# Recurrence scan: the output y summed by features instead of by tokens

## The chip, the cores and the metric

One core of one Trainium2 chip runs the whole program in one launch. The metric is device microseconds of one execution; lower is better. Three timed runs of the kernel before and one profiled execution are at hand.

## The reference

Two residual blocks work on 512 tokens of 1024 features with a context of 256 tokens. The first block has two layers: neighbourhood attention and a mixture of experts, then a bidirectional RWKV-7 recurrence and a second mixture of experts. The second block has two hybrid layers. The change touches the recurrence alone. Cut to what matters, with 16 heads of 64 features:

```python
def _rwkv_step(S, inp):                      # S: one 64 x 64 state for each head
    r, w, kk, kka, kt, v = inp
    sk = jnp.einsum('bhij,bhj->bhi', S, kk)
    S = S * w[:, :, None, :] - sk[..., None] * kka[:, :, None, :] + v[..., None] * kt[:, :, None, :]
    return S, jnp.einsum('bhij,bhj->bhi', S, r)          # y of this token

# forward and backward over the context, then over the latent tokens from the context's states
S_f, y_f = _rwkv_scan(S0[0], (r, w[0], kk, kk * a[0], kt[0], v), False)
S_b, y_b = _rwkv_scan(S0[1], (r, w[1], kk, kk * a[1], kt[1], v), True)

def readout(y, r, kt, v, g, dtype):          # y = y_f + y_b
    mu = jnp.mean(y, axis=-1, keepdims=True)             # over the 64 features of a head
    var = jnp.mean(jnp.square(y - mu), axis=-1, keepdims=True)
    yn = ((y - mu) * lax.rsqrt(var + RW_GN_EPS)).reshape(B, T, -1) * ln_g + ln_b
    bonus = jnp.sum(jnp.sum(r[None] * kt * r_k, axis=-1, keepdims=True), axis=0) * v
    return ((yn + bonus.reshape(B, T, -1)).astype(dtype) * g) @ w_o
```

The readout of the context is not needed in this layer, so y is summed for the 512 latent tokens only.

## The kernel before

The program is a list of stages, each written out by hand for the five queues: TensorE, ScalarE, VectorE, GpSimd, and SyncE for DMAs. Every queue runs in order. Semaphores count finished instructions, and a wait names an event, as `P.dve.at('y', q)`. Eight PSUM banks of 128 x 512 floats are handed out in rotation by `P.banks.take`; the next taker of a bank waits for the events that emptied it. A bank taken with `hold` is left out of the rotation until it is released.

**The scan (`rw_scan`, L2481).** The recurrence is worked in chunks of 128 tokens. There are 24 items, q = 0 to 23: six chunks in order, two directions, two groups of eight heads. Items 0 to 7 are the context, where only the state is needed; items 8 to 23 are latent (`lat(q)`). For one item, with G the masked products of features (`gram`), Z a triangular inverse, V the values by tokens, St the state and fm features by features:

- `gram(q)`: products of features on TensorE for each head into a bank of its own; VectorE multiplies by a mask into G (`main`).
- `x` (L2585): G's first part times values, plus features times state. ScalarE copies it to XU[:, 0].
- `v` (L2601): the values' part of the new state (label V,tm).
- `y` (L2585, latent items): G's second part times values (V,GG or V,b), plus features times state (St,fm or St,b). The output has tokens on partitions and 64 features of a head on columns. Even and odd heads lie in two banks, which are held.
- `u` (L2608): Z times x; ScalarE copies it to XU[:, 1].
- `s` (L2617): its part of the new state (XU,tm); VectorE adds it to St and scales it. In items 20 to 23 there is no new state.
- U products (L2624): G's last part times U, added to y, heads 0 to 3 behind `s`, heads 4 to 7 in `w`. Then VectorE copies or adds the two banks to the token-ordered y, `acc[:, chunk]`, in two instructions with a strided output (L2752).
- `level(q, 0..3)`: q5, z5, q6, z6 join blocks of the inverse of the next item: 32 x 32 and 64 x 64 products on TensorE, evicted by ScalarE to Q, T and Z. Each step waits for the eviction of the one before. Ahead of them ScalarE's `blocks` puts diagonal blocks into T and Z, which GpSimd has set to zero.
- `solve(u)`: VectorE solves triangular rows, two instructions a row, for chunks still to come; they end in iteration 13.

`rw_scan_order` (L2436) sets the order for all queues: in iteration q first `blocks` and `gram` of q + 1, then x, v, y of q, then q5(q+1), u, z5(q+1), s with the first half of the U products, q6(q+1), w with the second half, z6(q+1). VectorE's rows stand between these, three, three, three and two. A matmul on 32-bit floats shows as two weight loads and two matmul records. In labels, b, GG, fm, TZ and tm are the same buffers for items of different parity: b is memory lent by the weight ring.

**The readout (`Reader`, L2336).** For a chunk c it takes the steps mean, var, scale, mix and turn. Mean: VectorE sums y by heads (L2377), scales the sum and subtracts it, and ScalarE squares the result. Var: VectorE sums the squares, GpSimd raises to the power -1/2. Scale and mix are elementwise work on VectorE. Turn: TensorE transposes the chunk for the product with w_o, eight blocks of 128 x 128 (`pe_turns`, L266, label ident,mx), four into each of two banks. In iterations 20 to 23 one such step stands after each of u, s, w and the end, in the order of `READ` (L2332), for chunks 1, 2 and 3. In iteration 20 these are mean 1, var 1, mean 2, var 2. Chunk 0 is complete only after item 23; it is read in `rw_readout` (L2852), where TensorE meanwhile does the output products of chunks 1 and 2.

Of the kernel before, what the change touches and what calls it, by code (L numbers as in the profile page):

```python
# [12 lines left out]
AX = mybir.AxisListType.X  # L13
# [2322 lines left out]
class Reader:  # L2336
# [16 lines left out]

    def pe(self, e, what, c):
        if what == 'turn':
            e.wait_ge(*self.P.dve.at('readout', c))
            for half in range(2):
                pe_turns(self.P, e, ('rw_oT', c, half), [self.y[:, c, (4 * half + j) * 128:(4 * half + j + 1) * 128] for j in range(4)],
                         (self.P.act if half else self.P.dve, 'rw_oT', c, half))
# [12 lines left out]
    def dve(self, e, what, c):  # L2372
        P, y, hv, b16 = self.P, self.y[:, c, :], self.hv, self.b16
        m, r = self.st[:, c, 0, :], self.st[:, c, 1, :]
        if what == 'mean':
            e.wait_ge(*P.dve.at('y', self.last(c)))
            e.tensor_reduce(m, hv(y), AX, ADD).then_inc(*P.dve.inc())  # L2377
            e.wait_ge(*P.dve.last())
            e.tensor_scalar(m, m, 1.0 / 64, None, MUL).then_inc(*P.dve.inc())
            e.wait_ge(*P.dve.last())  # L2380
            e.tensor_tensor(hv(y), hv(y), b16(m), SUB).then_inc(*P.dve.inc('ycentred', c))
        if what == 'var':
# [98 lines left out]
def rw_scan(P, I, ring, F, Tm, Ad, Td, vd, Lm, acc, V, sa, sT, R):  # L2481
# [29 lines left out]
    lat = lambda q: chunk(q) < 4  # L2511
# [19 lines left out]
    def pe(e):  # L2531
# [47 lines left out]
        def recur(q, step):  # L2579
# [4 lines left out]
            half = lambda b, h: P.psum[64 * (h % 2):64 * (h % 2) + 64, b, (h // 2) * 64:(h // 2) * 64 + 64]  # L2584
            if step in 'xy' and (step == 'x' or lat(q)):  # L2585
                i = 'xy'.index(step)
                banks = []
                for p in range(2):
                    b, free = P.banks.take((step, q, p), (P.act, 'x', q) if step == 'x' else (P.dve, 'y', q), hold=step == 'y')
                    banks.append(b)  # L2590
# [5 lines left out]
                for h in range(8):  # L2596
                    e.matmul(P.psum[:, banks[h % 2], sh(h // 2)], G[:, h, i * 128:i * 128 + 128], vh(h), h < 2, False)
                for h in range(8):
                    ins = e.matmul(P.psum[:, banks[h % 2], sh(h // 2)], hd(fm[q % 3][:, i], h), state(h), False, step == 'x')
                ins.then_inc(*P.pe.inc(step, q))  # L2600
            if step == 'v' and n < 5:  # L2601
# [22 lines left out]
            if step in ('s', 'w') and lat(q):  # L2624
                e.wait_ge(*P.act.at('u', q))
                for h in range(4) if step == 's' else range(4, 8):
                    b = P.banks.place[('y', q, h % 2)]
                    ins = e.matmul(P.psum[:, b, sh(h // 2)], G[:, h, 384:512], XU[:, 1, sh(h)], False, True)
                ins.then_inc(*P.pe.inc())
                if step == 'w':  # L2630
                    for p in range(2):
                        P.banks.release(('y', q, p))
            if step == 'w':
# [57 lines left out]
    def dve(e):  # L2691
# [43 lines left out]
        def recur(q, step):  # L2735
# [8 lines left out]
            if step == 'w' and lat(q):  # L2744
# [4 lines left out]
                elif chunk(q) == 3:  # L2749
                    for s in s_td:  # L2750
                        e.wait_ge(*s.at('td', 0))
                for p in range(2):  # L2752
                    yo = y[:, chunk(q), hg * 512:hg * 512 + 512].rearrange("p (k e i) -> p e k i", e=2, i=64)[:, p]
                    src = P.bank('y', q, p)[:, 0:256].rearrange("p (k i) -> p k i", i=64)
                    if seen:
                        e.tensor_tensor(yo, yo, src, ADD).then_inc(*P.dve.inc())
                    else:
                        e.tensor_copy(yo, src).then_inc(*P.dve.inc())
                P.dve.name('y', q)
# [92 lines left out]
def rw_readout(P, I, mod, outs, ring, acc, V, R, loads):  # L2852
# [7 lines left out]
    def pe(e):  # L2860
        fence(P, e, 'rw_scan')

        def product(c, n):
# [1113 lines left out]
```

## Time and profile before

| | us |
|---|---|
| median of three runs | 4425.95 |
| lowest, highest | 4419.4, 4429.31 |
| the profiled execution: span, first to last instruction | 4426.1 |
| TensorE busy | 3954.2 (89%) |
| TensorE weight loads busy | 2295.7 (52%) |
| VectorE busy | 1662.8 (38%) |
| ScalarE busy | 1131.9 (26%) |
| GpSimd busy | 430.0 (10%) |

Of the profiled execution no time is listed apart from its span; no other work lies around the span. Engines in the rows are PE (TensorE matmuls), PEld (its weight loads), DVE (VectorE), ACT (ScalarE), POOL (GpSimd) and SP (SyncE). Times are microseconds from the start of the span. Ends of matmuls are modelled and include the drain, so that a group of matmuls seems to overlap the next by a little. The scan runs from about 1890 to 2426, the output products of the readout follow until about 2485.

### The profile page before, as it was taken

Reading aid. Unit: us, or ns where it says so; the run is one execution under the profiler, and the core shown is the slowest. Engines: PE = TensorE matmul, PEld = TensorE weight load, DVE = VectorE, ACT = ScalarE, POOL = GpSimd, SP = SyncE. Lnnn points to the kernel's source line nnn. Section 1 sums busy time; section 2 is a strip of 40 time slices with the busy share of each in tenths; the row PEclk is TensorE's granted clock in tenths of the full one; section 3 lists DMA queues with packets and bytes.
Section 4 is the critical chain, followed back from the end, with each engine's and each line's share of the span. In section 5 each row is a group of like instructions: output and inputs, shape, how many; then the busy total and the mean of one; then the engine's idle time right before and its main releaser. Section 6 shows DMA issues by size and latency. Waiting matters only on the chain.

```text
span 4426.1 us, 58380 instructions
## 1 busy us (share of the span) xinstructions
PE 3954.2 (89%) x25387; PEld 2295.7 (52%) x25387; DVE 1662.8 (38%) x3000; ACT 1131.9 (26%) x2163; POOL 430.0 (10%) x450
## 2 busy tenths in 40 slices
PE   7997897999998995478999798888989999989998
PEld 4546644333334444367898432223456754456764
DVE  2206622122124137845645412223644422654322
ACT  2114412111103256533343110001143211133211
POOL 2200011000000112301012100000002200001210
PEclk9999998999999997656797899999989999989999
DMA  6331033988973229824242399995103322112221
GB/s 239 115 122 62 18 116 136 373 323 321 361 298 138 102 82 318 266 75 117 83 128 65 148 386 409 409 409 211 43 20 121 105 78 80 41 38 95 105 77 47
DMA packets 358672, 739.07 MB, mean 167 GB/s; under 512 B 67184, under 2 KB 143456, under 8 KB 358416
## 3 DMA queue, kind: packets, MB, share of 16 engines
q1 hardware_dynamic: 348416, 697.93, 43.5%
q0 software_dynamic: 10000, 37.41, 2.4%
q8 instruction: 200, 3.28, 0.3%
q14 instruction: 56, 0.46, 0.0%
HBM read 673.39 MB, written 61.89 MB: 166 GB/s over the span
## 4 chain that ended last, share of the span: by engine, by line
PE 75%; DMA 10%; DVE 8%; ACT 4%; issue 1%; SPq 1%; POOL 1%; POOLq 0%; DVEq 0%; ACTq 0%
PE ps L62 73%; DMA raw<-in_moe_w_dram 7%; PE ps L66 2%; DMA b<-in_ada_w_dram 1%; DVE mx L75 1%; ACT naS L72 1%; DVE nast L90 1%; SPq L117 1%; DVE o L75 1%; DVE ps L75 1%; DMA a<-in_ada_w_dram 0%; DVE spr L75 0%; DVE sT L75 0%; DMA c<-in_w_in_dram 0%; ACT c L72 0%
## 5 line engine op out<-in xcount | busy, mean ns | idle before, releaser
L62 PE MATMUL ps<-raw,xinT 128*64 128x512 f32 (+1 forms) x4096 | 596.5, 493 | 54.4 <-DMA raw<-in_moe_w_dram 45.7
L62 PE MATMUL ps<-c,hT 128*128 128x512 f32 (+2 forms) x1024 | 419.6, 564 | 6.5 <-ACT hT L72 4.3
L62 PEld LDWEIGHTS ps<-raw,xinT 128*64 128x64 f32 (+1 forms) x4096 | 194.4, 123 | 436.8 <-issue 286.4
L62 PE MATMUL ps<-wp,hp 128*128 128x512 f32 x1536 | 361.5, 397 | 10.3 <-DVE wp L75 10.3
L62 PE MATMUL ps<-a,nahT 128*128 128x512 f32 x768 | 338.1, 597 | 5.7 <-ACT nahT L72 5.2
L62 PEld LDWEIGHTS ps<-wp,hp 128*128 128x128 f32 x1536 | 291.7, 190 | 77.5 <-DVE wp L75 10.8
L62 PEld LDWEIGHTS ps<-c,hT 128*128 128x128 f32 x1024 | 192.1, 192 | 200.4 <-issue 194.9
L62 PE MATMUL ps<-raw,hidT 128*64 128x512 f32 x1024 | 239.7, 603 | 16.8 <-DMA raw<-in_moe_w_dram 16.5
L62 PEld LDWEIGHTS ps<-a,nahT 128*128 128x128 f32 x768 | 144.1, 191 | 178.6 <-issue 177.9
L62 PE MATMUL ps<-c,oT 128*128 128x512 f32 x512 | 222.8, 592 | 1.4 <-ACT oT L72 1.4
L62 PE MATMUL ps<-xr,b 128*128 128x512 f32 (+1 forms) x432 | 161.4, 534 | 9.1 <-ACT xr L72 4.5
L75 DVE TENSOR_TENSOR mx<-mx,ps 128x512 f32<-128x512 f32 (+1 forms) x164 | 105.9, 659 | 167.1 <-PE ps L62 166.8
L62 PEld LDWEIGHTS ps<-c,oT 128*128 128x128 f32 x512 | 97.0, 190 | 117.0 <-issue 111.0
L75 DVE TENSOR_TENSOR wp<-c,wp 128x1536 fp32r<-128x1536 f32 x32 | 56.3, 1758 | 261.3 <-ACT wp L72 261.3
L62 PEld LDWEIGHTS ps<-raw,hidT 128*64 128x64 f32 x1024 | 67.2, 137 | 149.0 <-issue 112.8
L62 PE MATMUL ps<-hT,c 128*128 128x512 f32 x320 | 143.1, 608 | 0.0
L72 ACT ACTIVATE wp<-c 128x2048 fp32r<-128x2048 f32 x32 | 61.2, 1913 | 290.2 <-PE ps L62 277.2
L72 ACT ACTIVATE hidT<-ps 128x512 f32<-128x512 f32 x32 | 19.1, 597 | 453.3 <-PE ps L66 453.3
L75 DVE TENSOR_TENSOR hid<-hid,ps 128x512 f32<-128x512 f32 x64 | 44.0, 687 | 238.4 <-ACT hid L72 216.2
L62 PEld LDWEIGHTS ps<-xr,b 128*128 128x128 f32 x432 | 82.4, 193 | 87.1 <-issue 71.0
L75 POOL TENSOR_TENSOR wp<-c,wp 128x512 fp32r<-128x512 f32 x32 | 91.0, 2843 | 343.3 <-ACT wp L72 343.3
L62 PEld LDWEIGHTS ps<-hT,c 128*128 128x128 f32 x320 | 61.9, 195 | 79.9 <-issue 79.9
(455 smaller groups left out, 5751.7 us busy)
## 6 DMA issues: line engine op xcount, KB each, us to landing
raw<-in_moe_w_dram SPq DMA_DIRECT2D x384, 1024.0 KB, 9.9
c<-in_w_in_dram SPq DMA_DIRECT2D x28, 2048.0 KB, 9.1
a<-in_ada_w_dram SPq DMA_DIRECT2D x16, 2048.0 KB, 13.0
b<-in_ada_w_dram SPq DMA_DIRECT2D x8, 2048.0 KB, 10.5
a<-in_na_w_qkv_dram SPq DMA_DIRECT2D x6, 2048.0 KB, 18.9
c<-in_w_branch_dram SPq DMA_DIRECT2D x16, 512.0 KB, 4.1
c<-in_w_out_dram SPq DMA_DIRECT2D x4, 2048.0 KB, 9.1
c<-in_w_ple_gate_dram SPq DMA_DIRECT2D x4, 2048.0 KB, 7.8
```

The lines of the kernel that those rows point to most:

```text
L62: return self.e.matmul(out, lhsT, rhs, start=start, stop=stop, skip_group_check=True) if self.e is not None else self
L66: return self.e.transpose(out, in_, ident[0:k, 0:k]) if self.e is not None else self
L72: return self.e.activation(*a, **k) if self.e is not None else self
L75: return self.e.tensor_tensor(*a, **k) if self.e is not None else self
L90: return self.e.tensor_reduce(*a, **k) if self.e is not None else self
L117: return self.e.dma_start(*a) if self.e is not None else self
```

## The change

y is summed transposed. For the G and U products the values or U, 128 tokens by 64 features, become the stationary operand, and 128 columns of G move; for the state product the state, 64 by 64, is stationary and 128 columns of features move. The output of a head has its 64 features on partitions, even heads on 0 to 63, odd heads on 64 to 127, and the 128 tokens on columns. So one bank holds all eight heads, as four pairs, and one instruction evicts it. `acc[:, chunk]` holds y by features until the readout: there TensorE turns a chunk back into tokens, eight 128 x 128 blocks into two banks, ahead of the mean, and VectorE takes the sums and the subtraction from the two banks. The chunk 0 turns stand at the start of `rw_readout` on TensorE.

```diff
--- before.py
+++ after.py
@@ -2352,6 +2352,11 @@
         return {1: 19, 2: 19, 3: 21, 0: 23}[c]
 
     def pe(self, e, what, c):
+        if what == 'mean':
+            e.wait_ge(*self.P.dve.at('y', self.last(c)))
+            for half in range(2):
+                pe_turns(self.P, e, ('rw_y', c, half), [self.y[:, c, (4 * half + j) * 128:(4 * half + j + 1) * 128] for j in range(4)],
+                         (self.P.dve, 'ycentred', c))
         if what == 'turn':
             e.wait_ge(*self.P.dve.at('readout', c))
             for half in range(2):
@@ -2373,12 +2378,16 @@
         P, y, hv, b16 = self.P, self.y[:, c, :], self.hv, self.b16
         m, r = self.st[:, c, 0, :], self.st[:, c, 1, :]
         if what == 'mean':
-            e.wait_ge(*P.dve.at('y', self.last(c)))
-            e.tensor_reduce(m, hv(y), AX, ADD).then_inc(*P.dve.inc())
+            for half in range(2):
+                e.wait_ge(*P.pe.at('rw_y', c, half))
+                e.tensor_reduce(m[:, 8 * half:8 * half + 8], hv(P.bank('rw_y', c, half)), AX, ADD).then_inc(*P.dve.inc())
             e.wait_ge(*P.dve.last())
             e.tensor_scalar(m, m, 1.0 / 64, None, MUL).then_inc(*P.dve.inc())
             e.wait_ge(*P.dve.last())
-            e.tensor_tensor(hv(y), hv(y), b16(m), SUB).then_inc(*P.dve.inc('ycentred', c))
+            for half in range(2):
+                e.tensor_tensor(hv(y[:, 512 * half:512 * half + 512]), hv(P.bank('rw_y', c, half)),
+                                m[:, 8 * half:8 * half + 8].unsqueeze(2).to_broadcast([128, 8, 64]), SUB).then_inc(*P.dve.inc())
+            P.dve.name('ycentred', c)
         if what == 'var':
             e.wait_ge(*P.act.at('ysq', c))
             e.tensor_reduce(r, hv(self.y[:, 5, :]), AX, ADD).then_inc(*P.dve.inc('yss', c))
@@ -2582,11 +2591,11 @@
             vh = lambda h: V[:, ch, hg * 512 + h * 64:hg * 512 + h * 64 + 64]
             state = lambda h: St[64 * (h % 2):64 * (h % 2) + 64, z, hg * 4 + h // 2, :]
             half = lambda b, h: P.psum[64 * (h % 2):64 * (h % 2) + 64, b, (h // 2) * 64:(h // 2) * 64 + 64]
-            if step in 'xy' and (step == 'x' or lat(q)):
-                i = 'xy'.index(step)
+            across = lambda b, h: P.psum[64 * (h % 2):64 * (h % 2) + 64, b, sq(h // 2)]
+            if step == 'x':
                 banks = []
                 for p in range(2):
-                    b, free = P.banks.take((step, q, p), (P.act, 'x', q) if step == 'x' else (P.dve, 'y', q), hold=step == 'y')
+                    b, free = P.banks.take(('x', q, p), (P.act, 'x', q))
                     banks.append(b)
                     for f in free:
                         e.wait_ge(*f)
@@ -2594,10 +2603,21 @@
                 e.wait_ge(*s_v.at('rw_scan'))
                 e.wait_ge(*(P.dve.at('state', q - 4) if n else P.dve.at('state0')))
                 for h in range(8):
-                    e.matmul(P.psum[:, banks[h % 2], sh(h // 2)], G[:, h, i * 128:i * 128 + 128], vh(h), h < 2, False)
+                    e.matmul(P.psum[:, banks[h % 2], sh(h // 2)], G[:, h, 0:128], vh(h), h < 2, False)
                 for h in range(8):
-                    ins = e.matmul(P.psum[:, banks[h % 2], sh(h // 2)], hd(fm[q % 3][:, i], h), state(h), False, step == 'x')
-                ins.then_inc(*P.pe.inc(step, q))
+                    ins = e.matmul(P.psum[:, banks[h % 2], sh(h // 2)], hd(fm[q % 3][:, 0], h), state(h), False, True)
+                ins.then_inc(*P.pe.inc('x', q))
+            if step == 'y' and lat(q):
+                b, free = P.banks.take(('y', q), (P.dve, 'y', q), hold=True)
+                e.wait_ge(*P.dve.at('gram', q, 7))
+                e.wait_ge(*(P.dve.at('state', q - 4) if n else P.dve.at('state0')))
+                for f in free:
+                    e.wait_ge(*f)
+                for h in range(8):
+                    e.matmul(across(b, h), vh(h), G[:, h, 128:256], h < 2, False)
+                for h in range(8):
+                    ins = e.matmul(across(b, h), state(h), hd(fm[q % 3][:, 1], h), False, False)
+                ins.then_inc(*P.pe.inc('y', q))
             if step == 'v' and n < 5:
                 b, free = P.banks.take(('s', q), (P.dve, 'sum', q), hold=True)
                 for f in free:
@@ -2623,13 +2643,12 @@
                 P.banks.release(('s', q))
             if step in ('s', 'w') and lat(q):
                 e.wait_ge(*P.act.at('u', q))
+                b = P.banks.place[('y', q)]
                 for h in range(4) if step == 's' else range(4, 8):
-                    b = P.banks.place[('y', q, h % 2)]
-                    ins = e.matmul(P.psum[:, b, sh(h // 2)], G[:, h, 384:512], XU[:, 1, sh(h)], False, True)
+                    ins = e.matmul(across(b, h), XU[:, 1, sh(h)], G[:, h, 384:512], False, True)
                 ins.then_inc(*P.pe.inc())
                 if step == 'w':
-                    for p in range(2):
-                        P.banks.release(('y', q, p))
+                    P.banks.release(('y', q))
             if step == 'w':
                 P.pe.name('recur', q)
 
@@ -2749,13 +2768,11 @@
                 elif chunk(q) == 3:
                     for s in s_td:
                         e.wait_ge(*s.at('td', 0))
-                for p in range(2):
-                    yo = y[:, chunk(q), hg * 512:hg * 512 + 512].rearrange("p (k e i) -> p e k i", e=2, i=64)[:, p]
-                    src = P.bank('y', q, p)[:, 0:256].rearrange("p (k i) -> p k i", i=64)
-                    if seen:
-                        e.tensor_tensor(yo, yo, src, ADD).then_inc(*P.dve.inc())
-                    else:
-                        e.tensor_copy(yo, src).then_inc(*P.dve.inc())
+                yo = y[:, chunk(q), hg * 512:hg * 512 + 512]
+                if seen:
+                    e.tensor_tensor(yo, yo, P.bank('y', q), ADD).then_inc(*P.dve.inc())
+                else:
+                    e.tensor_copy(yo, P.bank('y', q)).then_inc(*P.dve.inc())
                 P.dve.name('y', q)
 
         rw_scan_order(const, skip, skip, gram, blocks, skip, recur, solve, lambda *r: R.dve(e, *r), skip)
@@ -2859,6 +2876,7 @@
 
     def pe(e):
         fence(P, e, 'rw_scan')
+        R.pe(e, 'mean', 0)
 
         def product(c, n):
             i = loads[n]
```

## Rows read from the trace of the kernel before

**Rows 1.** Table of windows, items 14 to 19: busy us and records, clock, DMA
```profile
core 0: us, PE busy (x) PEld busy (x) DVE busy (x) ACT busy (x) POOL busy (x), PEclk, DMA share, GB/s
...
2240.00:2280.00 40.00, 39.99 (x618) 36.69 (x620) 14.76 (x29) 16.67 (x40) 3.69 (x4) 1.00 0.53 166
```

**Rows 2.** Chain of waits, the scan and the products: start us, us, what
```profile
2119.41 0.43 DVE St L75
...
2256.62 18.35 PE ps L62 x274
...
2360.30 2.91 POOL th L75
...
2458.02 27.48 PE ps L62 x64
```

**Rows 3.** Timeline of PE, one item: start us, us, engine, line, operation, tiles, shape
```profile
2257.24 1.10 PE L62 MATMUL ps<-XU,b 128*128 128x64 f32 x8
2258.29 1.14 PE L62 MATMUL ps<-TZ,GG 64*64 64x64 f32 x16
2259.36 1.10 PE L62 MATMUL ps<-XU,b 128*128 128x64 f32 x8
2260.39 1.14 PE L62 MATMUL ps<-TZ,Q 64*64 64x64 f32 x16
...
2268.70 2.00 PE L62 MATMUL ps<-V,GG 128*128 128x64 f32 x16
2270.63 1.11 PE L62 MATMUL ps<-St,fm 64*128 64x64 f32 x16
2271.67 0.69 PE L62 MATMUL ps<-b 32*32 32x32 f32 x32
```

**Rows 4.** Timeline of ACT, the same item: z5's and q6's evictions
```profile
2256.66 1.57 ACT L72 ACTIVATE TZ<-ps 32x256 f32<-32x256 f32 x4
2259.47 0.59 ACT L72 ACTIVATE Q<-ps 64x512 f32<-64x512 f32 x1 [1.23 <-PE ps L62]
```

**Rows 5.** Timeline of PE in the attention stage, values stationary
```profile
491.31 1.31 PE L62 MATMUL ps<-naPT,mx 128*64 128x128 f32 x20
```

**Rows 6.** Timeline of PE, starts of x, item 10's y: idle before and releaser last
```profile
2129.86 2.06 PE L62 MATMUL ps<-V,GG 128*128 128x64 f32 x16 [2.38 <-DVE b L75]
...
2134.80 3.68 PE L62 MATMUL ps<-V,GG 128*128 128x64 f32 x16
2138.41 1.97 PE L62 MATMUL ps<-St,fm 64*128 64x64 f32 x16
...
2160.34 2.00 PE L62 MATMUL ps<-V,b 128*128 128x64 f32 x16
...
2180.25 1.97 PE L62 MATMUL ps<-V,GG 128*128 128x64 f32 x16 [1.48 <-DVE b L75]
...
2228.44 1.97 PE L62 MATMUL ps<-V,GG 128*128 128x64 f32 x16 [0.56 <-DVE b L75]
```

**Rows 7.** Timeline of DVE, the reduce of mean 1
```profile
2340.87 1.21 DVE L90 TENSOR_REDUCE th<-mx 128x16 f32<-128x1024 f32 x1
```

**Rows 8.** Groups by form: count, busy us, mean ns, idle; 512 columns from PSUM
```profile
L90 DVE TENSOR_REDUCE nast<-ps 128x1 f32<-128x512 f32 x32 | 22.1, 692 | 1.1
...
L75 DVE TENSOR_TENSOR qn<-ps,qrs 128x512 f32<-128x512 f32 x24 | 16.6, 692 | 49.0 <-POOL qrs L75 49.0
```

**Rows 9.** Timeline of PE, u and q6 of iteration 20, turns, products
```profile
2345.10 2.00 PE L62 MATMUL ps<-XU,TZ 128*128 128x64 f32 x16
...
2350.33 1.96 PE L62 MATMUL ps<-b 64*64 64x64 f32 x16 [1.44 <-ACT b L72]
...
2395.47 1.04 PE L66 MATMUL ps<-ident,mx 128*128 128x128 f32 x8
...
2426.93 30.21 PE L62 MATMUL ps<-b,V 128*128 128x512 f32 x64 [0.73 <-ACT V L72]
```

**Rows 10.** Timeline of ACT, the square of mean 1
```profile
2347.76 1.06 ACT L72 ACTIVATE mx<-mx 128x1024 f32<-128x1024 f32 x1
```

## The prediction

> **What bounds the kernel now.** I read the shares on the page first, then the table of windows over the recurrence scan, the chain of waits through it, the timelines of TensorE, ScalarE and VectorE for single items, and last the groups of instructions elsewhere that price the new shapes. The scan has 24 items (chunk, direction, group of eight heads); items 8 to 23 add to y. I name the steps of an iteration as the code does: gram(q+1), x, v, y, q5, u, z5, s, a first half of the U products, q6, the second half (w), z6. Three regimes follow each other.
>
> Items 14 to 19 are bound by TensorE: it is busy 39.99 of 40 us at clock 1.00, VectorE and ScalarE under half [rows 1], and the chain stays on it through equal pieces of 18.35 us, one an item, five of them in a row [rows 2]. In an item the y step is two groups, 2.00 and 1.11 us, and the U products two halves of 1.10 (labels XU,b) [rows 3]. The next group starts some 0.07 before a group's end, which is drain.
>
> Items 8 to 13 are bound by a loop through VectorE, which still solves rows: the state sum St just behind step s, rows, y's eviction, a transpose, the first evictions of gram, and only then TensorE's next x. For item 9 this runs from 2119.41 to 2129.86 [rows 2, 6]. TensorE idles 2.38, 1.48 and 0.56 us before x of items 10, 12 and 14 [rows 6].
>
> Behind the first two of these idles the granted clock is at its lower level, 1.2 GHz: item 10's y step takes 3.68 and 1.97 us. From x to x item 10 takes 30.5 us (2129.86 to 2160.34), item 11 at full clock 19.9 [rows 6].
>
> Items 20 to 23 carry the readout of chunks 1, 2 and 3 between their steps, and the chain passes from engine to engine.
>
> **The change part by part.**
>
> *G times values.* Eight matmuls are 16 records, two passes each. Now 128 columns of G are loaded and 64 columns move: 2.00 us. Afterwards 64 columns of values are loaded and 128 of G move, heads alternating between column halves. The attention stage has this shape and this alternation: 20 records naPT,mx in 1.31 us [rows 5], so 16 in 1.05. Saved: 0.95. If the halves did not overlap, 16 records of 128 columns would take 1.8 (from the price of streaming below): 0.2 saved. I take the like row.
>
> *State times features.* Now 64 rows by 128 columns, row halves alternating, two banks: 1.11. Afterwards a 64x64 tile on the diagonal, 128 columns moving, both halves into one bank. No row shows this. Overlapping, it costs what naPT costs, 1.05. Serial, each record streams 128 columns; 64 records of 512 take 27.48 us [rows 2], so 0.107 each, 16 in 1.72, with drain 1.8: a loss of 0.7. Below 1.05 nothing speaks for it. I take no change, since the 32*32 records of q5, on two row groups and two column groups of one bank, come at 32 in 0.69 [rows 3], 22 ns each where 32 columns alone stream for 27: some do overlap.
> The Trainium skill (TensorEngine Tiling, Restrictions and Gotchas, Gotcha 1) says that different row tiles write to different PSUM banks and cannot access the same one simultaneously. By that rule this step is serial and the sum shrinks as in rival A; the q5 row contradicts its strict form, but no run here shows 64-row tiles.
>
> *U products.* A half is 8 records: 1.10 now, about 0.6 after (8/20 of 1.31, and the drain). But the first half covers a wait: z5's evictions on ScalarE end at 2256.66 + 1.57 = 2258.23 [rows 4], and q6 starts at 2258.29 [rows 3]. It can't start earlier, so this half saves nothing; q6 will wait some 0.5 us. The second half covers q6's eviction, which ends at 2260.06 [rows 4], while z6 starts at 2260.39 [rows 3]: 0.27 to gain.
>
> So an item bound by TensorE saves 0.95 + 0.27 = 1.2 us.
>
> *The items bound through VectorE.* Of the loop, only x to s lies on TensorE, and only the y step in it is cut: 0.95 each for items 8, 9, 11 and 13. The U halves come behind s and lengthen the idle before x, by about 0.3. Items 10 and 12, at half clock, are bound by TensorE: y goes from 3.68 + 1.97 to twice 2.10 and saves 1.45, and U, priced as y is, falls from about 2.0 to 1.15 a half. There z5's eviction is covered by s and U even so: 1.7. Together 3.2 each.
>
> *Eviction and banks.* One 128x512 operation replaces two of 128x256, some 0.1 us of VectorE, counted at nothing: in the items bound by TensorE it is idle work, in the others within the bounds. y takes one bank instead of two, which turns the rotation: x, s and y still follow gram's first four evictions, which are over by then, and gram's first pair no longer waits for y's bank. That could give item 8 up to 1 us; not counted.
>
> To x of item 20: 4 x 0.95 + 2 x 3.2 + 6 x 1.2 = 17.4 us earlier.
>
> *Readout of chunks 1 to 3.* Each mean is preceded by 8 turns, 1.04 us at full clock [rows 9], and sums from PSUM: two reduces and two subtracts of 0.69 [rows 8] where one reduce of 1.21 [rows 7] and a subtract of that size stood, 0.3 more. Its place costs more. Mean 1 now starts at 2340.87, right behind gram's evictions, with TensorE still in x and y. Afterwards its reduce waits for turns that TensorE, in order, issues only behind u: with item 20 begun as now, u starts at 2344.15 instead of 2345.10 [rows 9], the turns end at 2347.1, and the centred values stand at 2349.9. Behind them on ScalarE's queue come the square, now at 2347.76 [rows 10], and z5's four evictions, for which q6 waits 1.44 us already [rows 9]. So q6 moves from 2350.33 to 2352.6. Mean 2 takes the bank that y left, so half its turns wait for y's eviction; behind its centring stand the square, a reduce, GpSimd's power (2.91 [rows 2]), the memset queued behind that power, and ScalarE's blocks, which q5 of item 22 needs. I get q5 of item 22 2.6 us late against an unchanged start of item 20: what y saves in items 20 and 21 is eaten, and more.
> The half clock in this stretch then pays back: item 21's second U half 1.0; mean 3 is again late and costs about 1; y of item 23 gives 1.5 and its U products 1.6. Turn 3 ends 0.9 earlier than now, relative to item 20.
>
> *Chunk 0.* Its 8 turns go in front of the output products, at half clock (times 1.84, as y) about 1.8 us on the path. The rest of mean 0 lies under the 30.21 us of products [rows 9]; without that cover the 3 us of the mean and the rest of its readout would be exposed.
> The tail is thus 0.9 later in all; I bound it by 2 earlier (mean 1's wait hidden) and 5 later (another item at half clock for a part).
>
> Sum: -17.4 + 0.9 = -16.5. The profiled execution spans 4426.1 us, and the median of the three runs is 4425.95, so the sum is carried over as it is: 4409.6, called 4409. What follows the scan is released by its end and moves with it.
>
> **The rivals.**
> A. State times features is serial. For it: no row of diagonal 64x64 pairs. Against: q5. It costs 0.7 in fourteen full-clock items and 1.3 in two: 12 to 13 us, 4422.
> B. The clock falls more often. The idles before x grow by 0.3, and each steady item gets two new ones of about 0.5 and 0.1 us. An item at 1.2 GHz costs 30.5 - 19.9 = 10.6 us now, about 8.4 after the change. Against: the clock stayed up behind 0.56 us before item 14. For: it fell behind 1.48. One such item more gives 4418, two 4426, three 4435: from the third the kernel is slower than before.
> C. The reverse: item 10 or 12 keeps the full clock, as the moment at which its idle falls has moved. One such item gives 4401. Against: its idle is as long as before.
> D. Column halves give nothing and the readout is paid for: 0.2 an item saved, 4424 to 4430. naPT speaks against it.
>
> **How the numbers follow.** Forecast 0.50 (own range 4403 to 4415); C 0.17; A 0.13; B with one item 0.10, two 0.03, three or more 0.04; D 0.03. What a measurement of this kernel can tell from no change is about 0.2%, 9 us: faster is below 4417. Faster: 0.49 + 0.17 + 0.04 of B's first case = 0.70. Slower: B's last case and the ends of B's second and D, 0.06. The same: 0.24. Leaving out 2 in 10, the range reaches into C and takes in A: 4395 to 4425.
>
> **What would show it.** Items 14 to 19 near 17.15 us; 16 V,GG and 16 St,fm records in 1.05 (A: St,fm in 1.8; D: V,GG in 1.8); q6 waiting half a microsecond for ScalarE; mean 1's first reduce only behind the turns after u, and q6 of item 21 waiting 4 us; turns ahead of the products. It is wrong if items 14 to 19 stay above 18 us, if a new stretch at 1.2 GHz stands in them, or if from x of item 20 to the products the kernel loses over 5 us.

## The result, and the profile after

The changed kernel takes 4391.14 us (median of 4 runs, 4385.24 to 4402.03) against 4423.52 for the kernel before beside it: ratio 0.9913, 95% interval 0.9896 to 0.9929. The medians lie 32 us apart; the ratio, which is not that of the medians, makes it 38. A second set on another chip gave 4396.42 against 4431.77, ratio 0.9922 (0.9901 to 0.9944), 35 us. The forecast was 16.5 us, the range began at 4395: the direction was right, the gain about twice as large. The profiled execution took 4385.24 us with a span of 4383.5.

The items bound by TensorE first. The table of windows, a stretch within items 14 to 19 of the changed kernel (answers to [rows 1]; busy us and records of each engine, clock, DMA share, GB/s):

```profile
2240.00:2280.00 40.00, 38.17 (x732) 33.63 (x729) 14.37 (x26) 18.86 (x45) 5.54 (x6) 1.00 0.47 150
```

Timeline of TensorE there, most of one item (answers to [rows 3]):

```profile
2234.96 2.00 PE L62 MATMUL ps<-V,GG 128*128 128x64 f32 x16
2236.89 1.11 PE L62 MATMUL ps<-St,fm 64*128 64x64 f32 x16
2237.93 0.69 PE L62 MATMUL ps<-V,tm 128*64 128x64 f32 x16
2238.44 1.05 PE L62 MATMUL ps<-GG,V 128*64 128x128 f32 x16
2239.42 1.09 PE L62 MATMUL ps<-fm,St 64*64 64x128 f32 x16
2240.44 0.69 PE L62 MATMUL ps<-b 32*32 32x32 f32 x32
...
2244.26 0.61 PE L62 MATMUL ps<-GG,XU 128*64 128x128 f32 x8
2245.41 1.14 PE L62 MATMUL ps<-b 64*64 64x64 f32 x16 [0.54 <-ACT b L72]
2246.48 0.66 PE L62 MATMUL ps<-GG,XU 128*64 128x128 f32 x8
```

And ScalarE's evictions of z5 in the same item (answers to [rows 4]):

```profile
2243.79 1.57 ACT L72 ACTIVATE b<-ps 32x256 f32<-32x256 f32 x4
```

Here every step is near its forecast: the y step's two groups take 1.05 and 1.09, a U half 0.6, and q6 waits 0.54 us for z5's eviction, which ends at 2245.36. An item takes 17.0 us (x at 2234.96, the next at 2251.96) where 17.15 was forecast.

The surprise stands ahead of it. Timeline of TensorE in item 10 of the changed kernel (answers to [rows 6]):

```profile
2115.75 2.90 PE L62 MATMUL ps<-V,GG 128*128 128x64 f32 x16 [2.83 <-DVE b L75]
2118.58 1.97 PE L62 MATMUL ps<-St,fm 64*128 64x64 f32 x16
2120.48 1.12 PE L62 MATMUL ps<-V,tm 128*64 128x64 f32 x16
2121.39 1.92 PE L62 MATMUL ps<-GG,V 128*64 128x128 f32 x16
2123.24 1.15 PE L62 MATMUL ps<-fm,St 64*64 64x128 f32 x16
2124.32 0.69 PE L62 MATMUL ps<-b 32*32 32x32 f32 x32
```

The clock still falls behind the idle time before x, as before the change: x slows down in its middle, and G times values still takes 1.92. But state times features, right behind, is at full speed (1.15), and so is the rest of the item. Before, the low clock lasted from x into the next item's gram, whose 32 records took 5.86 us where they take 3.72 at full clock. Window of item 10 and timeline of that gram, kernel before:

```profile
2129.90:2160.30 30.40, 30.40 (x288) 27.75 (x288) 16.12 (x39) 8.41 (x20) 2.90 (x4) 0.55 0.18 54
```

```profile
2154.56 5.86 PE L62 MATMUL ps<-fm 64*128 64x256 f32 x32
```

Three stretches show what that is worth: from x of item 8 to x of item 14, from there to x of item 20, and from there to the output products. Table of windows, kernel before:

```profile
core 0: us, PE busy (x) PEld busy (x) DVE busy (x) ACT busy (x) POOL busy (x), PEclk, DMA share, GB/s
2082.10:2228.40 146.30, 135.58 (x1730) 123.96 (x1728) 83.18 (x209) 47.56 (x113) 12.13 (x14) 0.79 0.30 83
2228.40:2338.50 110.10, 110.04 (x1728) 100.80 (x1728) 42.00 (x81) 47.90 (x115) 12.98 (x13) 1.00 0.43 127
2338.50:2426.90 88.40, 81.96 (x858) 75.46 (x856) 48.06 (x61) 27.38 (x60) 16.78 (x12) 0.72 0.14 41
```

The same stretches of the changed kernel:

```profile
2070.80:2201.00 130.20, 111.21 (x1731) 96.96 (x1729) 83.43 (x205) 47.85 (x114) 12.13 (x14) 0.90 0.35 94
2201.00:2303.00 102.00, 98.16 (x1729) 86.42 (x1729) 41.62 (x75) 47.95 (x114) 12.98 (x13) 1.00 0.46 137
2303.00:2386.60 83.60, 71.62 (x891) 62.63 (x890) 48.70 (x63) 27.29 (x60) 17.67 (x13) 0.80 0.16 44
```

The clock has two levels, so a mean of 0.79 over 146.3 us is 2 x 0.21 x 146.3 = 61 us at the lower one; 0.90 over 130.2 is some 26. The stretches give -16.1, -8.1 and -4.8; what is left from the products on is 2.2 shorter (before, the first 5 us of the products ran at the low clock). That is 31 us. The profiles differ by 42.6: item 8 starts 11.3 earlier as well, behind instructions that are the same in both. That start wanders (2070.8 here, 2086.6 in the second profile of the changed kernel, 2076.6 to 2082.1 in four with the scan of before up to there); I count it as scatter. In the second profile (e9 below) the same sum is 25 us, for the tail alone gains only 0.4 there.

### The profile page after: what moved, and what is told of

Same layout as the page of the kernel before. It is cut to its first block, busy times and chain, and to the rows that moved or that the text cites. A ratio compares the mean times of both kernels' runs of the same rounds, so it can differ in the third digit from the quotient of the medians.

```text
span 4383.5 us, 58420 instructions
## 1 busy us (share of the span) xinstructions
PE 3901.1 (89%) x25419; PEld 2237.1 (51%) x25419; DVE 1660.8 (38%) x2992; ACT 1132.4 (26%) x2163; POOL 427.3 (10%) x450
## 4 chain that ended last, share of the span: by engine, by line
PE 74%; DMA 10%; DVE 9%; ACT 5%; issue 1%; SPq 1%; POOL 1%; POOLq 0%; DVEq 0%; ACTq 0%
PE ps L62 72%; DMA raw<-in_moe_w_dram 7%; PE ps L66 2%; DMA b<-in_ada_w_dram 2%; DVE mx L75 1%; ACT naS L72 1%; DVE nast L90 1%; SPq L117 1%; DVE o L75 1%; DVE spr L75 1%; DVE sT L75 1%; DVE ps L75 1%; DMA a<-in_ada_w_dram 0%; DMA sa<-Ad 0%; ACT TZ L72 0%
## 5 line engine op out<-in xcount | busy, mean ns | idle before, releaser
L62 PE MATMUL ps<-xr,b 128*128 128x512 f32 (+1 forms) x432 | 159.6, 529 | 10.2 <-DVE xr L81 5.6
L75 DVE TENSOR_TENSOR mx<-mx,ps 128x512 f32<-128x512 f32 x156 | 105.0, 684 | 155.1 <-PE ps L62 154.8
```

The costliest lines, as they stand in the source:

```text
L62: return self.e.matmul(out, lhsT, rhs, start=start, stop=stop, skip_group_check=True) if self.e is not None else self
L75: return self.e.tensor_tensor(*a, **k) if self.e is not None else self
```

## The experiments

The theory after the comparison, T1: the gain beyond the forecast is the clock's. It falls as before, but a denser y step brings it back within some 7 us instead of 24 to 27. The main rival, T2: the shorter groups alone count, and the clock only goes along. Beside them stands the price of the turns. Times are given as ratios to the kernel before on the same chip.

**e1: the scan alone.** The changed scan, the readout of before; without the turns the readout takes y by features.

```
-            for half in range(2):
-                pe_turns(self.P, e, ('rw_y', c, half), ...)
```

> The scan of the changed kernel (y by features) with the readout of the kernel before: no turns ahead of the mean, which reads acc as it lies; so mean and variance run over the wrong axis, and the output is not the reference's. It prices the turns. Theory T1 (the sum was missed through the clock: the denser y step ends each stretch at 1.2 GHz after about 7 us, and the readout costs little): 3 to 7 us faster than the changed kernel, about 0.2 to 0.4% below its 4391, ratio to before near 0.991. Theory T2 (the turns cost nothing and the readout's part of the gain is real): within 2 us of the changed kernel. Forecast of the prediction for this part: the readout's wait at q6 of item 21 (3.75 us idle in the changed kernel) falls to about 1.4 us.

Measured: 0.9904 (0.989 to 0.9919). That overlaps both intervals of the changed kernel, so the total prices the turns no better than a few us. q6 of item 21 waits 1.89 us where about 1.4 was expected. The last stretch, by the same windows:

```profile
2315.90:2391.10 75.20, 67.08 (x859) 58.68 (x857) 47.73 (x57) 27.30 (x60) 16.77 (x12) 0.80 0.17 48
```

75.2 us against 88.4 before: without the turns the new y step and U take 13 us off the tail. Items 8 to 13 take 130.0.

**e2: the turns alone**, the scan of before with the readout of after (it turns a y that already stands by tokens).

```
+            for half in range(2):
+                pe_turns(self.P, e, ('rw_y', c, half), ...)
```

> The scan of the kernel before with the readout of the changed kernel: 32 turns added, sums and subtraction from PSUM, y turned although it lies by tokens already, so that the output is not the reference's. T1: 3 to 8 us slower than before (ratio 1.001 to 1.002), q6 of item 21 idle about 4 us instead of 1.4, 8 turns ahead of the products. T2: no difference, within 0.05%.

Measured: 1.0022 (1.0013 to 1.0031), 10 us slower.

```profile
2333.00:2437.50 104.50, 95.80 (x890) 88.67 (x889) 49.38 (x68) 27.35 (x60) 18.43 (x13) 0.65 0.13 39
```

All of it is in the tail: 104.5 against 88.4, at a clock of 0.65 (the span grew by 10.6 of these 16 us, as item 8 started 5.5 earlier). So the tail of the changed kernel is a difference of two large terms, not a small one.

**e3: G times values of y in its old orientation**, into the one bank, all else changed (y mixes two layouts).

```
-                    e.matmul(across(b, h), vh(h), G[:, h, 128:256], h < 2, False)
+                    e.matmul(P.psum[:, b, sh(h)], G[:, h, 128:256], vh(h), h == 0, False)
```

> The changed kernel with one part undone: G times values of the y step again with G stationary (128 columns loaded, 64 moving, all eight heads into one bank), state and U products as in the changed kernel; y is a mixture and the output not the reference's. By durations alone (T2) this costs 0.95 us in 16 items at full clock, twice that where the clock is low: 15 to 18 us slower than the changed kernel, and the stretches at 1.2 GHz in items 10 and 12 stay near 7 us. By the clock (T1) the stretches in items 8 to 13 grow again, above 15 us each as before the change, items 10 and 12 take 25 us or more, and the total is 25 us or more slower than the changed kernel, near the kernel before.

Measured: 0.9988 (0.9976 to 1.0001). Undoing this single group gives nearly everything back: by the two ratios of the changed kernel it costs 33 or 29 us, where T2 had 15 to 18 and T1 25 or more. The twelve times spread from 4411 to 4435 us, and the profiled one is the highest, so its stretches are long for this kernel. Its TensorE timeline in item 10:

```profile
2126.77 3.65 PE L62 MATMUL ps<-V,GG 128*128 128x64 f32 x16 [2.84 <-DVE b L75]
2130.35 1.97 PE L62 MATMUL ps<-St,fm 64*128 64x64 f32 x16
...
2133.30 3.68 PE L62 MATMUL ps<-V,GG 128*128 128x64 f32 x16
2136.91 1.97 PE L62 MATMUL ps<-fm,St 64*64 64x128 f32 x16
```

The idle time before x is that of the changed kernel (2.84), but state times features (the last row) is still at the low clock, and so is the rest: this item takes 30.8 us, and item 13, with the other long fall, 29.4. Items 8 to 13 take 147.2 us at 0.78, as before the change, although the state product and U are still in their new shapes. The steady items take 18.1, so the group itself is worth 1.1 there. In items 10 and 13 it takes 3.68 us against 1.92, both at the low clock. So of the 17 us that items 8 to 13 lose against the changed kernel, 4 x 1.1 + 2 x 1.8 = 8 at most are the group, and the rest is the clock.

**e4: dense work added to the kernel before**, three 128x128x512 matmuls behind y of items 8 to 13.

```
+                if step == 'y' and q < 14:
+                    for h in range(3):
+                        ins = e.matmul(P.psum[:, b, :], G[:, h, 128:256], V[:, chunk(q), ...], h == 0, h == 2)
```

> The kernel before, with work added and nothing removed: behind the y step of items 8 to 13 stand three more matmuls of 128x128 by 512 columns (6 records) into a spare bank that nobody reads. At full clock they cost 6 x 0.429 = 2.6 us an item. T2 (only durations count): 15 to 23 us slower than before, and the stretches at 1.2 GHz in items 10 and 12 stay at 24 to 27 us. T1 (a dense group raises the clock): these stretches fall below 12 us, items 10 and 12 take under 27 us although they do more, and the total is within 8 us of the kernel before. T3 (the clock falls and rises by chance from run to run): no relation to the added work.

Measured: 1.0035 (1.0023 to 1.0047), 15 us slower: the total that T2 gave. Its TensorE timeline in item 10 shows the clock, though:

```profile
2143.68 1.97 PE L62 MATMUL ps<-St,fm 64*128 64x64 f32 x16
2145.58 5.49 PE L62 MATMUL ps<-V,GG 128*128 128x512 f32 x6
2151.00 0.69 PE L62 MATMUL ps<-b 32*32 32x32 f32 x32
```

Behind the dense group q5 takes 0.69, its time at full clock [rows 3], and item 10 keeps the full clock from there: 28.7 us instead of 30.5, although the group cost 5.42. Item 12 takes 30.2 instead of 29.2, with 5.32 for its group. The mean clock of the two is 0.76 and 0.77, so each is at the low clock for some 14 us, where T2 had 24 to 27 and T1 under 12; T1's other signs, under 27 us an item and a total within 8 us, were missed too. Item 13 has a new fall. Over the six items the groups cost three times about 2.77, 5.42, 5.32 and 4.07, some 23 us; the stretch grew by 15.4. So 8 us net came back, and I had priced the groups too low for the total to tell.

**e5: two dense matmuls before x** of items 10 and 12 of the kernel before.

```
+                if q in (10, 12):
+                    for i in range(2):
+                        e.matmul(P.psum[:, banks[0], :], fm[q % 3][:, i, 0, :], V[:, chunk(q), ...], True, True)
```

> The kernel before, with two 128x128x512 matmuls issued ahead of x's wait for its data in items 10 and 12 only, where TensorE stands idle for 2.38 and 1.48 us and the granted clock then falls; x overwrites what they leave, so the result is untouched. In the run with three such matmuls behind y each took 0.92 us at the full clock, so two are 1.85 us: they fit the first idle time and overrun the second by 0.4 us. T1 (the low clock of items 10 and 12 is what the change took back; idle before x brings it, sparse 64-column work keeps it): the clock stays at 1.00 through both items, each takes 20 to 22.5 us instead of 30.5 and 29.2, and the total is about 15 us below before (ratio 0.995 to 0.998). T2 (the items are long for another reason, data arriving late; the clock only goes along): items keep 29 to 31 us, the total is 0 to 3 us above before.

Measured: 1.001 (0.9995 to 1.0024), a miss for T1's number, and two things in the edit were other than said. x and y share these lines, so the matmuls also went ahead of y, where they alter its sum: four groups, not two. And what x waits for is its bank, so they came behind the idle time, not into it. The first group in the timeline, and the windows of items 10 to 13:

```profile
2128.83 1.95 PE L62 MATMUL ps<-V,fm 128*128 128x512 f32 x4 [2.39 <-DVE b L75]
```

```profile
2128.80:2151.80 23.00, 21.86 (x296) 18.68 (x297) 14.31 (x36) 8.02 (x20) 2.89 (x4) 1.00 0.21 57
2151.80:2180.70 28.90, 28.89 (x289) 26.47 (x289) 13.48 (x37) 8.42 (x21) 1.84 (x2) 0.59 0.39 110
2180.70:2205.20 24.50, 21.91 (x298) 18.67 (x297) 15.12 (x35) 7.57 (x18) 1.84 (x2) 1.00 0.28 76
2205.20:2237.30 32.10, 32.09 (x288) 29.28 (x288) 15.57 (x39) 8.42 (x21) 1.84 (x2) 0.52 0.21 67
```

In item 10 the clock stayed at 1.00, with dense work right behind an idle time of 2.39 us. In item 12 it stayed too, but there x's group follows gram without idle time this time. The falls came one item later, in 11 and 13, which had kept the clock before, behind idle times of 1.12 and 2.34 us, and lasted as long as ever. So an idle time doesn't always bring a fall (e11 below shows that dense work behind it doesn't always prevent one), and taking one fall away gained nothing here, with the thin y step: another followed.

**e6: U's products in the old orientation**, y's new.

```
-                    ins = e.matmul(across(b, h), XU[:, 1, sh(h)], G[:, h, 384:512], False, True)
+                    ins = e.matmul(P.psum[:, b, sh(h)], G[:, h, 384:512], XU[:, 1, sh(h)], False, True)
```

> The changed kernel with U's products in the old orientation (64 columns a head over all partitions of the one bank), G times v of the y step new; the sum mixes the two layouts, so y is wrong. The prediction priced the first half of U at nothing and the second at 0.27 us an item. If those terms are right and G times v alone sets how fast the clock comes back: items 14 to 19 take 17.0 + 0.2 to 0.4 us, items 8 to 13 about 130 to 134 us from x to x, total 3 to 8 us above the changed kernel (ratio 0.992 to 0.994). If the denser U products are needed too for the clock: items 8 to 13 take 138 us or more and the total is 12 us or more above the changed kernel (ratio over 0.994).

Measured: 0.9932 (0.9916 to 0.9948), some 8 us above the changed kernel's first ratio and 4 above its second, with overlapping intervals. Its windows of items 8 to 13 and 14 to 19:

```profile
2073.60:2201.60 128.00, 113.59 (x1730) 101.50 (x1729) 82.29 (x203) 47.53 (x113) 12.12 (x14) 0.92 0.35 95
2201.60:2305.40 103.80, 103.76 (x1728) 93.60 (x1728) 41.63 (x75) 47.87 (x115) 12.97 (x13) 1.00 0.44 133
```

The steady item takes 17.3, so U is worth 0.3, as the prediction's 0.27 had it. Items 8 to 13 lose nothing in this profile, at a clock of 0.92: U's new shape isn't needed for the clock there.

**e7: the state product behind z5**, so that it fills q6's wait.

```
                 for h in range(8):
                     ins = e.matmul(across(b, h), vh(h), G[:, h, 128:256], h < 2, False)
-                for h in range(8):
-                    ins = e.matmul(across(b, h), state(h), hd(fm[q % 3][:, 1], h), False, False)
...
+            if step == 's' and lat(q):
+                b = P.banks.place[('y', q)]
+                for h in range(8):
+                    ins = e.matmul(across(b, h), state(h), hd(fm[q % 3][:, 1], h), False, False)
```

> The changed kernel with the product of state and features of y issued behind z5 instead of within the y step, so that it lies in front of s and fills q6's 0.54 us wait for ScalarE. If that wait is real and nothing else ends late: items 14 to 19 take 16.5 instead of 17.0 us and items 8 to 13 some 0.5 us less each, total 4 to 7 us below the changed kernel (ratio about 0.990). Rival: the y step, now without the state product, is thinner where the clock has to rise; the low stretches of items 10, 12 and 13 grow past 6.8 us and take 5 us or more back, ratio 0.991 or above.

Measured: 0.9937 (0.9921 to 0.9953): the rival. Windows and item 10's timeline:

```profile
2077.80:2220.50 142.70, 125.22 (x1731) 111.03 (x1729) 82.46 (x203) 47.62 (x114) 12.13 (x14) 0.77 0.32 87
```

```profile
2126.39 1.92 PE L62 MATMUL ps<-GG,V 128*64 128x128 f32 x16
2128.24 1.07 PE L62 MATMUL ps<-b 32*32 32x32 f32 x32
2129.23 3.68 PE L62 MATMUL ps<-XU,TZ 128*128 128x64 f32 x16
```

The steady items go to 16.3 us, better than expected. But without the state product behind G times values the clock stays low through q5 and u, and items 8 to 13 take 142.7 us instead of 130.2. The work is the same; 1.0 us of dense matmuls a few groups later costs 12.5 us. With e3 this is the strongest evidence for T1.

**e8: the same without the turns** (the readout takes y by features).

> The changed scan with the state product behind z5, and the readout of before (no turns, mean and subtraction from SBUF). With the turns at about 0.1 to 0.2% of the time (the run with the turns alone: ratio 1.0022) and the late state product at 4 to 7 us, about 10 us below the changed kernel: ratio 0.988 to 0.990. If the turns cost nothing in the new scan (q6 of item 21 waits for something else), it equals the run with the late state product alone.

Measured: 0.9896 (0.9878 to 0.9914), the lowest of all, and not a version, as it leaves the turns out. Against e7 beside it (0.9937) they cost some 0.4%; the intervals don't overlap. In the profiles the tail takes 72.4 us against e7's 82.6; another 4.8 us lie in items 8 to 13, which this edit leaves as in e7: 137.9 us, at 0.80. For in item 10 the clock is back right behind G times values, with no state product there:

```profile
2129.76 1.92 PE L62 MATMUL ps<-GG,V 128*64 128x128 f32 x16
...
2132.49 2.00 PE L62 MATMUL ps<-XU,TZ 128*128 128x64 f32 x16
```

So G times values alone can bring the clock back: it did in items 10 and 13 here, and not in 11 and 12 nor in e7's items 10 to 13. The late state product thus costs 8 to 12.5 us in items 8 to 13. The state product alone did not bring it back in e3's items 10 and 13.

**e9 to e12: repeat, and attempts at a better version**, on one chip. e9 is the changed kernel.

> The changed kernel itself, as the measure on the same chip for the three beside it and for the spread of its stretches: ratio 0.990 to 0.993. T1 expects again short low stretches of the clock in items 9 to 13 (two to four of 3 to 10 us, not one of 24 or more), and 128 to 133 us from the x of item 8 to that of item 14.

Measured: 0.9922 (0.9901 to 0.9944).

```profile
2086.60:2216.50 129.90, 111.11 (x1731) 96.92 (x1729) 82.50 (x203) 47.61 (x114) 12.12 (x14) 0.89 0.35 94
2216.50:2318.60 102.10, 98.25 (x1729) 86.46 (x1729) 41.60 (x75) 47.92 (x114) 12.97 (x13) 1.00 0.46 136
2318.60:2406.60 88.00, 75.87 (x891) 66.44 (x890) 48.81 (x63) 27.31 (x60) 17.69 (x13) 0.75 0.15 42
```

The first two stretches repeat to 0.3 us; the tail, at 0.75 instead of 0.80, takes 4.4 more.

e10 moves the state product in items 14 to 19 alone, and the turns of means 1 and 2 one step forward.

```
+            if step == 's' and 14 <= q < 20:
...
+            if q == 20 and step in 'xu':
+                R.pe(e, 'mean', 1 + 'xu'.index(step))
```

> The changed kernel with the state product behind z5 in items 14 to 19 alone, where the clock stays at 1.00, and the turns of mean 1 and mean 2 issued behind x and u of item 20 instead of u and s of it. The run with the late state product in all items showed 16.3 instead of 17.0 us in the steady items (6 times 0.7 is 4.2) and lost 12.5 us in items 8 to 13; here these keep their y step, so T1 expects 128 to 133 us for them and the 4.2 us for good. The turns a step earlier let the reduction of mean 1 start in DVE's 5.7 us of idle time, so that q6 of item 21 (3.75 us late by ScalarE's square of mean 1) waits 0 to 1 us: 2 to 4 us more. Sum 6 to 8 us below the changed kernel: ratio 0.989 to 0.990. If the loss of the earlier run had another reason than the clock in items 8 to 13, or the tail is set by TensorE's low clock anyway: 0 to 4 us.

Measured: 0.9903 (0.9886 to 0.9921), 5.9 us below e9 by the medians. The intervals overlap, so the total does not settle it; the stretches say more:

```profile
2214.10:2311.90 97.80, 97.24 (x1728) 86.36 (x1728) 41.55 (x75) 47.88 (x114) 12.98 (x13) 1.00 0.48 141
2311.90:2393.00 81.10, 72.55 (x891) 63.24 (x890) 48.91 (x64) 27.37 (x60) 17.68 (x13) 0.79 0.17 47
```

Items 14 to 19 take 4.2 us less, as expected, and q6 of item 21 waits 1.08 us instead of 3.75. The tail lies 2.5 and 6.9 us below the changed kernel's two, which differ by 4.4 themselves, so the gain there is not settled. Items 8 to 13, unchanged, took 133.5 in this profile, so that stretch scatters by 3 us or more.

e11 puts the two dense matmuls ahead of x of items 10, 12 and 13 of the changed kernel, with e5's lines in x alone; e12 joins it to e10.

> The changed kernel with two 128x128x512 matmuls (1.8 us at the full clock) ahead of x's wait for data in items 10, 12 and 13, where TensorE stands idle for 2.5 to 2.9 us and the clock then falls for 6.8 us. In the run that filled the idle time of the kernel before, the clock stayed up in the two items with the filling and fell one item later, for 24 and 31 us. If the low stretches are what items 10, 12 and 13 still lose: they go from 21.5, 23.1 and 20.8 to about 20 us each, total 3 to 6 us below the changed kernel. If, as there, the fall only moves to an item without filling (11 or 14), or VectorE's chain from the sum of one item to the x of the next sets 20 to 21 us an item anyway: within 3 us of the changed kernel.

> Late state product in items 14 to 19, early turns, and the filling ahead of x of items 10, 12 and 13, all in the changed kernel. If they add: 9 to 14 us below the changed kernel, ratio 0.988 to 0.990. If the filling moves the falls only: as the run with the first two.

Measured: e11 0.9921 (0.9904 to 0.9938), as e9; e12 0.9905 (0.9884 to 0.9926), as e10. e11's items 8 to 13, and the first group of item 10:

```profile
2077.10:2208.10 131.00, 112.05 (x1742) 93.13 (x1741) 82.26 (x203) 47.59 (x113) 12.12 (x14) 0.93 0.35 93
```

```profile
2122.03 2.85 PE L62 MATMUL ps<-V,fm 128*128 128x512 f32 x4 [2.83 <-DVE b L75]
```

The clock is 0.93 instead of 0.89, and the time the same: what the clock gains, the added matmuls take, three groups of 1.8 us or more, behind the idle time again. The clock fell in these items all the same, within the added group (2.85 us, where e5's took 1.95), but for less of each: their mean clock is 0.92 to 0.93, where the changed kernel's is 0.84 to 0.85. Whether VectorE's loop would hold the items at this length anyway is not settled.

## Why the prediction was wrong, point by point

**G times values: right.** 16 records in 1.05 us, as the attention row said; e3 puts it at 1.1 an item.

**State times features: right, rival A fell.** 16 records of diagonal 64x64 tiles, both halves into one bank, take 1.09 us, 64 ns from start to start where 128 columns stream for 107. The rule weighed in the prediction (the Trainium skill, TensorEngine Tiling, Restrictions and Gotchas, Gotcha 1), by which this step would be serial, does not hold here; the measurement decides. (The prediction's "no run here shows 64-row tiles" is too wide: St,fm in [rows 3] has them, in two banks; what no row showed is two of them in one bank.)

**U: right.** The first half turned into 0.54 us of wait ahead of q6, the second is worth 0.3.

**Items 14 to 19: right,** 8.1 us for a forecast of 7.2. Most of the rest is in the sums' first products, which now take 0.51 to the next start (2237.93 to 2238.44) and took 0.61 before (2268.09, below, to y at 2268.70 [rows 3]); the group behind them now has their tile shape. That this is why was not tested. Timeline of the kernel before:

```profile
2268.09 0.69 PE L62 MATMUL ps<-V,tm 128*64 128x64 f32 x16
```

**Items 8 to 13: the step that failed.** It read: "Items 10 and 12, at half clock, are bound by TensorE", and priced every group of them at that clock, "together 3.2 each". They gained 9.0 and 6.1 (from x to x, 30.5 to 21.5 and 29.2 to 23.1). I had taken the low clock as a property of the item; e3, e4 and e7 show it as a state that denser work ends sooner. In the sum's own terms, the 3.2 was mis-sized: it prices y and U at the low clock to the item's end, and the clock was back within y. Rival C asked whether the clock would fall at all, rival B whether more often; none asked how long it stays down. Two items of rival C would give 4393, near the measured 4391, but that is not what happened: the clock fell in both. The rows for the question were there: in [rows 6] y of item 10 runs at the low clock and only the next x at full speed again, with y and U in 64-column groups between, and that y's groups become dense was the change. The other four items gained 1.1 in all where 3.8 was forecast (1.9, 0.9, 0.1 and -1.8), so the gain of 16.1 for a forecast of 10.2 is a large miss upwards and a smaller one downwards. In item 11 VectorE's loop ends last: x waits 1.37 us, where it had no idle time. In item 13 there is a new low stretch behind an idle time of 2.87: in part rival B came true as well.

**The tail: the sum nearly right by luck, its terms wrong.** +0.9 was forecast; -4.8 and -0.4 came out in the two profiles. (The terms listed up to turn 3 give 0.5 earlier, not the 0.9 that was carried on.) The scan's part is -13 us (e1), the turns' part +16 without it (e2), +8 to +13 with it (83.6 and 88.0 against e1's 75.2). The steps named are there: q6 of item 21 waits, and the turns stand ahead of the products. TensorE's timeline of the changed kernel (answers to [rows 9]):

```profile
2316.50 1.96 PE L62 MATMUL ps<-b 64*64 64x64 f32 x16 [3.75 <-ACT b L72]
...
2385.68 1.06 PE L66 MATMUL ps<-ident,mx 128*128 128x128 f32 x8 [0.73 <-ACT V L72]
2386.58 27.63 PE L62 MATMUL ps<-b,V 128*128 128x512 f32 x64
```

But the clock falls within this wait of q6, before (1.44 us, [rows 9]) as after: q6 takes 1.96 us where 1.14 is its time at full clock. The mean clock of the tail differs between the kernels (0.72 before, 0.65 in e2, 0.80 in e1 and after), and the prediction priced it at the old stretches. How each wait moves each fall was not worked out.

**Left open.** What exactly makes the clock fall in one item and not in the next; why G times values alone brings it back in two of the eight items 10 to 13 of e7 and e8; why the start of item 8 wanders by 16 us; and how far VectorE's loop would bind items 8 to 13 if the clock never fell (items 9 and 11, at or near full clock, take 20.1 and 19.8).

## What to carry to other kernels

Where a stretch runs at the low clock, ask what would bring the clock back before pricing a change by the stretch's own durations: here the same matmuls in a denser shape, y's two groups in a row and U's, were worth 1.35 us an item at full clock and up to 9 in an item that had lost it. Order counts as well: moving one dense group into a visible wait of 0.54 us won 0.7 us in each steady item and lost 8 to 12.5 us in items 8 to 13, where the clock had to recover. A change in a stage with low stretches is worth a profile with one group at a time put back.

## What the runs showed of the hardware

Behind a long fall the granted clock stayed at 1.2 GHz through the whole item and into the next gram, 24 to 31 us, with TensorE busy throughout (30.40 of 30.40 us in item 10 before) and G times values in 64-column groups (before, e3, e5). With that product and the state product moving 128 columns on both column halves, one right behind the other, the clock of item 10 was back at 2.4 GHz when the second began (1.92 us, then 1.15); with the first alone it was back behind it in e8's item 10 and not in e7's. A group of three 128x128x512 matmuls had it back by its end (e4). Two such matmuls right behind an idle time of 2.39 us stayed at the full clock in e5; behind 2.83 us in e11 the clock fell within them. 64x64 tiles on the diagonal, writing both partition halves of one bank, ran at 64 ns a record against 107 for a serial stream of 128 columns.
